# Sample tile between the two prompt tiles, in a decoder trunk on eight cores

## What was changed

Tile 4 is put between tiles 0 and 1 in the first half, so in phases 1, 3, 5 and 7, and in every list that goes by `HALVES`. In the first FFN block of phase 1 the kernel before takes each tile's ab and y in turn; now tile 0 is taken alone, and then tiles 4 and 1 have their ab steps and after them their y steps. Two tables of counts follow the order of the tiles. `ORDER` is a new list of the same steps.

```diff
-HALVES = [[0, 1, 4], [2, 3]]
+HALVES = [[0, 4, 1], [2, 3]]
 ...
 ORDER = """
-O71 F3 O3 F O F4 O F O F3 O7 F2 O F O3 F O F2 O2 F2 O4 F O2 F2 O3 F O3 F O3 F O3 F O3 F O2 F O F O F
-O2 F2 O3 N F O2 F O3 F O4 F O2 F3 O2 F4 O F O F O F6 O2 F3 O F2 O F2 O F5 O F6 O F O F O2 F4 O F2 O
 ...
+O71 F2 O F3 O2 F O2 F2 N F O F3 O7 F3 O2 F O11 F O30 F O5 F7 O F7 O F3 O F2 O F15 O F5 O F3 O F2 O2
+F3 O F3 O2 F6 O F4 O F10 O2 F6 O F12 O F2 O2 F8 O2 F5 O F6 O F8 O F5 O F14 O2 F O F O F O F3 O F3 O2
 ...
-        self.fo_until = [0, 0, 8, 18, 16]
+        self.fo_until = [0, 8, 0, 10, 18]
 ...
             elif p == 1 and bi == 0:
-                order = [o for t in tiles for o in [("ab", pr, t) for pr in range(g // 2)] + [("y", m, t) for m in range(NCH)]]
+                order = [("ab", pr, 0) for pr in range(g // 2)] + [("y", m, 0) for m in range(NCH)]
+                order += [("ab", pr, t) for t in tiles[1:] for pr in range(g // 2)] + [("y", m, t) for m in range(NCH) for t in tiles[1:]]
```

More of the change, by code:

```diff
@@ L48 @@
 ORDER = """
-O71 F3 O3 F O F4 O F O F3 O7 F2 O F O3 F O F2 O2 F2 O4 F O2 F2 O3 F O3 F O3 F O3 F O3 F O2 F O F O F
-O2 F2 O3 N F O2 F O3 F O4 F O2 F3 O2 F4 O F O F O F6 O2 F3 O F2 O F2 O F5 O F6 O F O F O2 F4 O F2 O
-F O F2 O F3 O2 F O F O F3 O F6 O F2 O F10 O F6 O F O F2 O F O F4 O2 F3 O F2 O2 F O F6 O F4 O F3 O F3
-O F6 O F12 O F4 O F O F8 O F O F2 O F O F4 O F O F2 N F O F N O N F2 N2 F2 N3 F5 N F N F2 P F2 N P F
-N3 F P F2 P2 F2 N P2 F2 N F2 P N F N P N F2 B P N2 F2 N F N F3 N P3 F N P N F2 B F P N F B F2 P B F
@@ L54 @@
[L54 to L83, removed]
@@ L84 @@
-F O F O F O F2 O F O F2 B O6 F O F2 O F O F10 O F7 O F8 O F11 O F3 O F8 O F7 O F2 O F O F4 O F2 O F3
-O F O F3 O F4 O F O3 F O F6 O F6 O F9 O F3 O F O F2 O F2 O F5 O F2 O F3 O F3 O F9 O F2 O F O F O2 F2
-O3 F O5 F O F O2 F O2 F O F O F O3 F O F O19
+O71 F2 O F3 O2 F O2 F2 N F O F3 O7 F3 O2 F O11 F O30 F O5 F7 O F7 O F3 O F2 O F15 O F5 O F3 O F2 O2
+F3 O F3 O2 F6 O F4 O F10 O2 F6 O F12 O F2 O2 F8 O2 F5 O F6 O F8 O F5 O F14 O2 F O F O F O F3 O F3 O2
+F3 O F4 O2 F2 O F2 O F4 O2 F4 O F O F N F O F O F O F N O F2 O N O N2 F8 N F3 O F N2 F3 O F2 N2 F O2
@@ new lines @@
+N3 F2 N F P N P4 N P F2 N P N5 P2 F2 B N F N P2 F P N F P N B F6 N P B P F B P B F P3 F P F B3 F P F
+B2 P3 B P F P F2 B P2 B F2 B F2 B F B S3 P2 F2 P B F P F B F P2 F2 P F2 P S2 F B P2 B F B F P S4 P2
+F2 B S B2 P2 F P F P B F B P F3 P F B F P2 B P B P F2 P F2 B F P B2 P F2 P B F2 P F3 P B2 S F S P3 S
+B F S P B2 F2 P B2 F P2 S P B F P F P B F P2 S F2 S F B F S P2 F P B2 P F2 P F S F P B2 F P S F P3 F
+P2 F2 B3 F2 B P F B2 F4 P B P2 F B P2 B2 P3 B2 P F2 P B F B F P S B P B S P B S F S P2 B P2 F B F P
@@ new lines @@
+S P2 F P F B F2 P B P F B P S P S B F S B F P B P S F2 S P2 B F P B F3 P2 B F B F2 B F2 P B2 F B P N
+B4 F B P2 N P B P F2 B P N P B F B2 P B P2 F3 B N F P B F N F B F P N F P B F N B2 F B2 N B2 P2 F B
+P2 B F B P B2 F3 B F2 N B S N S F P B P3 F B F N B N B N B F B2 F N F2 B2 P B F3 N P B S F2 S P B2 F
+P3 F2 N F3 N F S F5 S N F S F B S F3 P S F3 P F2 P F2 P F P F S F B P B F B P2 F P3 F B2 F P F3 P F
+P F P2 F B2 F2 B P F B2 F P2 F2 B2 F3 P2 B P F P F2 P F P2 B F3 P F2 B F P B F B F P3 F P2 B2 F P F
@@ new lines @@
+B P2 F B F2 P2 B P B P B F4 P F2 P F2 P2 F B P B P F2 P2 B F2 P B2 F B P F P B F P F B2 P2 F P B F P
+F3 P2 B P F2 P B F P2 B F2 B F4 B P B P4 F P B F2 P B P2 F B P2 B2 F4 P F2 B2 F B F2 B3 F B2 F B F3
+B F B F P3 F3 P2 F3 B2 F3 B2 F5 B4 F B2 F2 O B F19 B F5 B F5 O F3 B F3 O2 F7 B F3 O2 F3 O2 F B F O
+F2 O F3 O2 F5 O2 F7 O F2 O F O F O2 F O2 F O2 F4 O F3 O F O F3 O2 F O F O4 F4 O F2 O2 F2 O F O2 F2 O
+F2 O F O F2 O2 F O F O F4 O2 F2 O2 F2 O F O2 F O F O F O2 F O F O2 F O2 F O F O F O F3 O2 F6 O F5 O2
@@ new lines @@
+F O F2 O F O F O F O2 F4 O2 F2 O2 F3 O2 F2 O F O F4 O F8 O2 F O2 F O2 F O F2 O F2 O F15 O F7 O F O
+F4 O F O F6 O F2 O2 F5 O2 F4 O N O F4 O F2 O F3 O F2 O F5 O F8 O F O F4 O F2 O F4 O F O F2 O F O F3
+O F2 O F3 O2 F11 O F5 O F4 O F2 O F6 O F5 O F2 O2 F3 O F O F4 O F4 O F2 O F5 O F4 O F17 O2 F3 O F3
+O2 F3 O F2 O F9 O F9 O F O F2 N F4 N2 F4 N F N O F O F3 N3 F4 N F N P2 N3 F P N F2 N P N F N F2 N P
+N P N B F P N F P N P2 F B P F P F N P2 F4 N F N P N F2 B F3 N F P B F2 B F2 P3 B P2 F B3 F2 P B F2
@@ new lines @@
+B F2 P F P F P2 B P B F P B P S B S2 P2 B P F S P S F2 B F3 P4 B F2 B P2 B F2 B S P2 S B S B2 P F2 S
+B S P F P4 B F3 B P F2 P B F B F P2 F2 P2 F B F P B2 P F B F P F B2 P2 F P F B P B P F B F P2 F S P
+S F2 B F S F B P S P F2 P B F2 P3 B2 F P2 B F S F S B F S F B P S P S F P B S P F P F2 B3 F P2 F2 B
+P3 B F B F3 B2 F P F P2 B P2 B P F P2 B2 P3 F B F P B F B P F B2 F B P F P2 S F S2 P2 F3 P2 F2 P B2
+S F S P B F B F S2 P F P B P S F B S B P S P2 B F3 B P3 F P F B P F B2 F2 P F P F B3 P F B2 F P N B2
@@ new lines @@
+P B2 F3 B P F B2 P B P F2 N P B P N F N P F B P B N B F N P N B F N B4 F P F N F2 N B3 N F P N B F P
+B P3 N P B F3 B F3 B F2 B F2 B F2 P F2 B6 F B N F2 B P2 F N S B P F B F P2 B2 F P2 F S N S N F3 S F4
+N F2 S F B F4 P F2 P3 F P F5 B F P B P B F4 P F P B2 S P S F B F3 S F P2 F2 P F3 B F2 P F2 P2 F B P
+B P S F B P F P S P2 B2 F P B P4 B F B F2 P B2 P F P F2 B F P2 F P F P F P2 F P F B P B3 P2 B2 P F P
+F P2 B F2 P F2 B2 F P F2 P B P2 B P B P B P2 F2 P2 B P B F B P F P2 F P F B2 F B F P B P3 F P F B P
@@ L87 @@
+F2 B P F4 B P3 F B2 F P2 B F P F4 B F P F P B2 P B P F3 B3 P F3 B F2 B2 F2 B P F6 B2 F5 B F5 B2 F4 B
+F B F2 B F3 B2 F B F5 O F2 B F B F2 O F B O F3 B F14 O F B F7 O F O F7 O F4 O3 F6 O2 F2 O B F O F5 O
+F3 O F2 O F O F6 O2 F5 O2 F O F7 O F3 O F2 O F7 O2 F O F6 O F2 O F2 O2 F7 O F4 O F10 O F3 O F5 O F4
+O F3 O4 F6 O F8 O F10 O F2 O F O F2 O F2 O F O F O2 F3 O F2 O F6 O3 F3 O7 F O5 F O4 F O F4 O F O2 F
+O18
 """
```

## What the kernel has to compute

```python
D_MODEL, BATCH, SEQ, DEPTH = 1024, 8, 2048, 4
DEC_BATCH, DEC_SEQ = 128, 8
D_FF = 2816

def swiglu(h, w1, w3, w2):
    return (jax.nn.silu(h @ w1) * (h @ w3)) @ w2

def trunk(x, pool_ctx, gla_S, pos, ...):
    for i in range(DEPTH):
        h = rmsnorm(x, norm_mix[i])
        j = i // N_MIXERS
        if i % N_MIXERS == 0:
            y, c = pool_mixer(h, pool_ctx[j], pos, pool_w[j], pool_scale[j])   # windows 2, 4, 8, 16
        else:
            y, S = gla_mixer(h, gla_S[j], ...)       # 4 heads, state carried along the sequence
        x = x + y
        x = x + swiglu(rmsnorm(x, norm_ffn[i]), ffn_w1[i], ffn_w3[i], ffn_w2[i])
    return rmsnorm(x, norm_final), ...

y_prompt = trunk(x_prompt, zeros, zeros, ...)        # (8, 2048, 1024)
y_sample = trunk(x_sample, state_pool, state_gla, ...)   # (128, 8, 1024)
```

## The kernel as it stood

| | |
|---|---|
| median of 3 runs | 2658.74 us |
| the profiled execution's own time | 2660.52 us |
| its span, slowest core (5) | 2658.8 us |
| spans of the 8 cores | 2646.3 to 2658.8 us |
| granted TensorE clock, mean | 0.994 (0.994 to 0.996) |
| PE matmul busy | 2614.5 us, 98% |
| PE weight load busy | 1365.4 us, 51% |
| VectorE (DVE) busy | 1489.6 us, 56% |
| ScalarE (ACT) busy | 1102.4 us, 41% |
| GpSimd (POOL) busy | 379.0 us, 14% |
| DMA, mean | 91 GB/s |

### One profiled run, no edit

One profiled execution on the slowest core, in us unless ns is written; L12 is line 12 of the kernel. 1 busy time (PEld: TensorE's weight loads), 2 busy tenths in 40 slices (PEclk: granted clock), 3 DMA queues, 4 the chain that ended last, 5 costly groups with the idle time before them and its releaser, 6 DMA issues.

```text
span 2658.8 us, 39309 instructions; the slowest of 8 cores (2646.3 to 2658.8 us)
## 1 busy us (share of the span) xinstructions
PE 2614.5 (98%) x15706; PEld 1365.4 (51%) x15706; DVE 1489.6 (56%) x2576; ACT 1102.4 (41%) x1771; POOL 379.0 (14%) x483
## 2 busy tenths in 40 slices
PE   6999999999999999999999999999999999999998
PEld 3445555555555555544445555555555555555445
DVE  5866456555676555576365435555557655544334
ACT  5332254645575543223222123554566465321112
POOL 1121102111111111111111110111211111001110
PEclk8999999999999999999999999999999999999999
DMA  8495538777856655566546554777866854436663
GB/s 196 54 114 64 72 57 103 132 112 127 121 86 102 82 71 76 87 80 73 72 56 83 69 69 64 91 116 128 130 108 80 137 70 60 54 51 105 81 101 95
DMA packets 409744, 241.08 MB, mean 91 GB/s; under 512 B 44990, under 2 KB 398782, under 8 KB 409532
## 3 DMA queue, kind: packets, MB, share of 16 engines
q0 software_dynamic: 366064, 181.79, 55.6%
q1 hardware_dynamic: 43212, 56.56, 6.8%
q10 hardware_dynamic: 288, 0.23, 0.0%
HBM read 392.39 MB, written 28.83 MB: 158 GB/s over the span
## 4 chain that ended last, share of the span: by engine, by line
PE 95%; DVE 2%; DMA 2%; ACT 0%; issue 0%; SPq 0%; POOL 0%; DVEq 0%; POOLq 0%
PE ps L527 94%; DMA fslot<-ffn_w 1%; PE ps L531 1%; DMA hT<-xin 1%; DVE arena L551 1%; DVE hT L547 1%; DVE arena L547 1%; DVE xT L547 0%; DVE hT L539 0%; ACT rstd L535 0%; DVE arena L539 0%; ACT hT L535 0%; ACT arena L535 0%; SPq L568 0%; DVE gb L539 0%
## 5 line engine op out<-in xcount | busy, mean ns | idle before, releaser
L527 PE MATMUL ps<-hT,fslot 128*128 128x512 bf16 (+1 forms) x7040 | 1347.4, 348 | 9.2 <-DMA fslot<-ffn_w 5.4
L527 PEld LDWEIGHTS ps<-hT,fslot 128*128 128x128 bf16 x7040 | 629.5, 98 | 655.1 <-issue 7.6
L527 PE MATMUL ps<-gb,fslot 128*128 128x512 bf16 (+1 forms) x3376 | 647.4, 349 | 1.1 <-DMA fslot<-ffn_w 1.1
L539 DVE TENSOR_TENSOR xT<-ps,xT 128x512 f32<-128x512 f32 (+1 forms) x816 | 465.1, 606 | 257.7 <-PE ps L527 255.9
L535 ACT ACTIVATE fth<-ps 128x512 f32<-128x512 f32 (+1 forms) x440 | 233.1, 532 | 821.8 <-PE ps L527 776.4
L539 DVE TENSOR_TENSOR gb<-fth,ps 128x512 bf16<-128x512 f32 (+1 forms) x440 | 263.6, 605 | 532.9 <-PE ps L527 499.3
L568 POOL DMA_DIRECT2D fslot<-ffn_w x270 | 234.9, 871 | 1699.8 <-PE ps L527 1632.4
L527 PEld LDWEIGHTS ps<-gb,fslot 128*128 128x128 bf16 x3376 | 303.1, 98 | 313.4 <-issue 3.5
L535 ACT ACTIVATE arena<-arena 128x256 bf16<-128x256 f32 (+4 forms) x445 | 217.7, 514 | 229.9 <-DVE arena L547 92.5
L527 PE MATMUL ps<-hT,gslot 128*128 128x512 bf16 (+1 forms) x1440 | 291.5, 347 | 1.6 <-DVE hT L539 1.5
L535 ACT ACTIVATE arena<-ps 128x512 bf16<-128x512 f32 (+5 forms) x343 | 172.8, 528 | 247.8 <-PE ps L527 218.4
(11 more groups left out here) (64 smaller groups left out, 1144.0 us busy)
## 6 DMA issues: line engine op xcount, KB each, us to landing
fslot<-ffn_w POOLq DMA_DIRECT2D x234, 512.0 KB, 7.4
gslot<-gla_w_in POOLq DMA_DIRECT2D x32, 512.0 KB, 7.7
arena<-sg_in SPq DMA_DIRECT2D x64, 256.0 KB, 3.9
ngs<-arena SPq DMA_DIRECT2D x64, 256.0 KB, 4.5
fslot<-ffn_w POOLq DMA_DIRECT2D x36, 384.0 KB, 6.7
y<-arena SPq DMA_DIRECT2D x17, 512.0 KB, 2.9
gslot<-gla_w_in POOLq DMA_DIRECT2D x32, 256.0 KB, 5.9
gslot<-gla_w_o POOLq DMA_DIRECT2D x16, 512.0 KB, 7.2
```

Of the source, the lines that this page charges most:

```text
L527: return self._fused(self.e.matmul(out, lhsT, rhs, start=start, stop=stop))
L539: return self._fused(self.e.tensor_tensor(out, in0, in1, op))
```

## Expected

TensorE was taken to bound the kernel, busy 2614.5 of 2658.8 us. New idle time of +16, weight waits of -5.4 and -1 elsewhere gave about +9.5 us, so 2668 us, range 2657 to 2677.

## Timing with the edit

The edit cost 1.0% of the run time.

The changed kernel takes 2688 us (2687.25, 2687.96 and 2688.66 in three runs; the kernel before had 2657.50 to 2660.73). The ratio is 1.0102, with a 95% interval of 1.0069 to 1.0135: 27 us slower by the ratio (29 us by the two medians), where 9.5 us slower had been forecast. All times and ratios here leave out runs in which the cores of one die were slowed at a lower granted clock, a run of the kernel before of 2692.02 us (0.981 to 0.991) among them.

The account below looks back on a forecast made before the run.

Parts of the forecast that it names:

- The sample's pooling is no longer covered: First FFN block: VectorE's pooling and norm for the sample tile lose tile 1's FFN as cover, so TensorE waits.
- When the sample is ready: First FFN block: sample tile ready about 20 us after 102, near 122 us, instead of its norm applied at 133.75.
- the old 31 us less some 9 us: First FFN block: VectorE's stretch from 102.4 to 133.75 us, less tile 1's gb and additions, some 9 us.
- 16 us of idle time: First FFN block: a new idle stretch of TensorE before the sample's matmuls, about 16 us.
- The sample's own matmuls in the stretch: First FFN block: about 4.5 us of TensorE transposes, pooling and norm matmuls for the sample during the wait.
- the clock drop of the old weight waits: First FFN block: the drop (clock 0.89) behind the old weight waits would move to the new stall rather than go.
- 5.4 us back from the weight waits: First FFN block: waits for the next block's weights, 5.4 us, should vanish because block 0's first weights come free earlier.
- Elsewhere idle is small and may shift by 1 or 2 either way.: Rest of the kernel: little idle (3.7 us from 1000 to 1800 us), shifting 1 or 2 us; summed as -1.
- The way to the other side: Sample chain stalls TensorE only 4 us; weight waits, clock loss, later idle go: 2651 us; over 0.2% faster given 0.10.

## Review

### Why the prediction was right in direction and too small

The main cause of the measured outcome, 27 us slower, is two stalls of unlike kind. One is in the first FFN block: TensorE waits for the sample tile's pooling and norm. The other is in the GLA phases: VectorE waits for the sample's state to be stored and loaded again, and TensorE waits behind it. With the first block alone put back the kernel took 2674 us instead of 2688, with two state steps alone moved later 2671, and with both 2664, against about 2661 for the kernel before. So the first stall costs 8 us by itself, the second 10.5 us by itself, 6 us come only where both are there, and about 3 us are from the rest of the change. Why the two together cost more than their sum is open.

- **The sample's pooling is no longer covered.** The prediction said that with the sample tile second, TensorE would finish tile 0 and then wait for work that VectorE used to do beside tile 1's FFN. Right: the same steps ran on VectorE, and TensorE went from no idle time to 10.9 us between 95 and 122 us.
- **When the sample is ready.** Forecast near 122 us, worked out from the old 31 us less some 9 us of tile 1's operations on VectorE. Its norm started at 121.08 us and the matmuls at 122.99, so the forecast was good to 1 us, with some luck. 31 less 9 is 22 and not the 20 that was used, which gives 124. And four of the operations taken off were tile 0's last additions (at 102.60 us in the kernel before, right after tile 0's last matmuls). Most of these left the stretch too, but only because the new list puts tile 0's last y steps behind the sample's pooling.
- **16 us of idle time.** It came as 10.9 us idle and 17 us at half clock, of which part fell in the idle time; the clock was a second way of paying the same stall, not an addition to a full 16 us. The sample's own matmuls in the stretch, put at 4.5 us, took 9 us there, and tile 0's held y matmuls filled almost 6 more. That the clock drop of the old weight waits would move to this stall was right; it also grew, from 6.8 to 17.1 us. The Trainium skill, in "TensorE: Matmul & The Clock Gate", section Terms, prices a throttled time at its length times one less the clock's share. By that the 17 us here would cost 8.5 us, an estimate and an upper bound, since TensorE was also idle in part of them. By the runs the whole block cost 8 us, idle time included and the vanished weight waits taken off.
- **5.4 us back from the weight waits.** These waits went, to 0.7 us. So the block's sum of 16 less 5.4, 10.6 us, was near the 8 us that the block costs by itself. When the block alone was changed in the kernel before, the slowest core was 7 us behind before 1100 us and lost 5 us more at a new weight wait of 3.9 us near 1139 us. The sum had no term for such a loss far behind the edit.
- **"Elsewhere idle is small and may shift by 1 or 2 either way."** This is the step that failed. It was put at 1 us of gain, and what came outside the first block was some 19 us of loss (27 less the block's 8). TensorE's waits after 200 us went from 3.9 to 15.8 us, with two stretches of 6.8 us and one of 3.4 us at half clock, where before there was one of 3.4 us. The prediction took idle time that was small before as a sign that it would stay so. It was small because the old list left 15 us or more between VectorE's first and fourth addition to the sample's state in each head. The fourth uses the buffer of the first, which must be stored and loaded again meanwhile. In two heads of the new list only 9.8 and 7.8 us lay between them, VectorE's wait for the load taken off, and the store and reload took 16.8 and 11.3 us. Moving just these two steps by 8 and 15 places gave back 16 us.
- **The way to the other side** (a tight sample chain, 2651 us) did not happen: the chain took about the time that was worked out.

Why a state wait on VectorE costs TensorE: VectorE takes its instructions in order. At 644 us in the changed kernel the prompt's state updates were ready, as the kernel with the moved step shows by running one at 644.29; they stood behind the addition until 653.73. The Trainium skill, "PSUM — Partial Sum Buffer", section Engine vs sequencer instructions, says the queues of ScalarE, VectorE and GpSimd are strict FIFO; the trace agrees, by these 9.4 us.

The length of the round trip comes from landing times, not only from the size of the load. In layer 1, head 2, the store took 7.3 us before its buffer could be reloaded, and from the reload's issue to the addition it was another 9.4 us, 256 KB each way. The Trainium skill, "DMA: Bandwidth & Descriptors", section Anatomy of one DMA — SWDGE (gpsimd) path, fits one DMA at about 2.0 us plus its bytes at 436 GB/s. For 256 KB that is an estimate of 2.6 us, or 5.2 us for both; this issue goes by another path, and with the DMA engines 98% busy the trace has 16.8 us, so the measurement decides.

### What to carry to other kernels

When a small tile's preparation runs on another engine, it needs a large tile's matmuls in front of it: putting the small tile second took away 5.4 us of weight waits and was still 8 us slower by itself. When a merged list of steps is replaced, look in the whole new list for the distance between each store and the step that needs the buffer again, and compare it with the measured round trip, not only with whether there is idle time now. A step that makes an in-order engine wait on DMA can be worth moving later: two such moves gave back 16 us here, though only 10.5 us with the first stall gone. And undo each of two losses alone and then both, because what each is worth can depend on the other.

### What the runs showed that was not expected

- TensorE sat at 1.2 GHz for 17.1 us on end near 103 to 121 us, although it was not idle throughout: it kept doing groups of three transposes with waits of 0.7 to 1.1 us between them. The clock fell after a wait of 3.8 us that ended at 102.76 us. It rose near 121 us, after the sample's pooling matmuls and tile 0's last y matmuls from 115 us on, and the long run at 122.99 us had it whole.
- Cores of one program differ by nearly as much as the changes under study. In the kernel before four cores span 2646.3 to 2647.7 us and four 2656.7 to 2658.8 us, and the gap opens early: the fifteenth FFN weight load goes out at 179.8 to 181.2 us on the fast four and at 187.4 to 189.2 us on the others, which alone wait for weights there (2.7 to 5.4 us between 120 and 200 us). With only the first block changed, the fastest four ended 14 us later and the slowest core 13 us later, of which about 7 us were lost in the block and the rest far behind it. The metric is the slowest core, so it hides what a change costs the fast ones.
- A weight wait can move far away. With only the first block changed, the slowest core had a new weight wait near 1139 us, about 1000 us behind the edit, in a stretch whose order of steps was that of before.
